# Overflow passes of a mixture of experts: nested instead of in sequence, count read one expert earlier, last scatters in four banks

## The diff under test

The three conditional passes stood one behind the other, each under its own condition `over > o`; now pass `o + 1` stands inside the body of pass `o`, on all four engines that have them. TensorE, ScalarE and VectorE read `over` between the seventh and the eighth expert's job instead of behind the eighth (the queue of SyncE did so already). The four scatters of the last result go to banks 0 to 3 instead of 6 and 7 in turn, and wait for the last users of those banks instead of for a free turn of banks 6 and 7.

```diff
--- before.py
+++ after.py
@@ -511,12 +511,17 @@
             over = sp_.value_load(jobs[0:1, 0:1], min_val=0, max_val=OVER_MAX)
             job(EXPERTS - 1, EXPERTS - 1,
                 lambda: sp_.value_load(jobs[0:1, 1:2], min_val=0, max_val=EXPERTS - 1))
-            for o in range(OVER_MAX):
-                with sp_.If(over > o):
-                    expert = sp_.value_load(jobs[0:1, 1 + o:2 + o], min_val=0, max_val=EXPERTS - 1)
-                    job(EXPERTS + o, expert,
-                        lambda: sp_.value_load(jobs[0:1, 2 + o:3 + o], min_val=0, max_val=EXPERTS - 1))
-                sp_.nop()
+
+            def passes(o):
+                if o < OVER_MAX:
+                    with sp_.If(over > o):
+                        expert = sp_.value_load(jobs[0:1, 1 + o:2 + o], min_val=0, max_val=EXPERTS - 1)
+                        job(EXPERTS + o, expert,
+                            lambda: sp_.value_load(jobs[0:1, 2 + o:3 + o], min_val=0, max_val=EXPERTS - 1))
+                        passes(o + 1)
+                    sp_.nop()
+
+            passes(0)
             for t in range(TT):
                 sp_.wait_ge(out_ready, t + 1)
                 sp_.dma_start(out[t * P:(t + 1) * P, :], acc[:, t, :]).then_inc(out_landed, 16)
@@ -768,13 +773,19 @@
                 act.wait_ge(unit_used, NJ * j + (N0 + NJ + NJ * h))
                 nc.scalar.activation(y_sb[:, :], ps[:, 4:6, :].rearrange("p b c -> p (b c)"), ACT.Copy).then_inc(y_ready, 1)
 
-            for e in range(EXPERTS):
+            for e in range(EXPERTS - 1):
                 job(e - e % 2, e % 2)
             over = act.value_load(jobs[0:1, 0:1], min_val=0, max_val=OVER_MAX)
-            for o in range(OVER_MAX):
-                with act.If(over > o):
-                    job(EXPERTS + o - o % 2, o % 2)
-                act.nop()
+            job(EXPERTS - 2, 1)
+
+            def passes(o):
+                if o < OVER_MAX:
+                    with act.If(over > o):
+                        job(EXPERTS + o - o % 2, o % 2)
+                        passes(o + 1)
+                    act.nop()
+
+            passes(0)
             normalise(5, acc)
 
 
@@ -1273,11 +1284,11 @@
             link(nc.vector.reciprocal(gate_w[:, 0, :], idx))
             link(tt(gate_w[:, 1, :], ex, gate_w[:, 0, :], ALU.mult))
 
-            def add_out(q, r, turn_):
+            def add_out(q, r, turn_, bank):
 
                 dve.wait_ge(misc_filled, FIRST + r + 1 + turn_)
                 piece = acc[:, q // 2, 512 * (q % 2):512 * (q % 2) + 512]
-                tt(piece, ps[:, 6 + r % 2, :], piece, ALU.add).then_inc(misc_free[r % 2], 1)
+                tt(piece, ps[:, bank, :], piece, ALU.add).then_inc(misc_free[r % 2], 1)
 
             def job(j, steps):
                 order.turns = steps * j
@@ -1292,7 +1303,7 @@
                         for r in rounds_at.get(n + 1, ()):
                             what, q = rounds[r][:2]
                             if what == "out":
-                                add_out(q, r, NR * j)
+                                add_out(q, r, NR * j, 6 + r % 2)
                             elif what == "turn":
                                 dve.wait_ge(het_hi, q + 1 + FE_CHUNKS * j)
                                 tt(het[:, q % 2, 1, :, :], ps[:, 6 + r % 2, :].rearrange("p (k s) -> p k s", s=P),
@@ -1311,22 +1322,27 @@
             JOB_STEPS = 7
             before = order.n
             for e in range(EXPERTS):
+                if e == EXPERTS - 1:
+                    over = dve.value_load(jobs[0:1, 0:1], min_val=0, max_val=OVER_MAX)
                 order.n = before
                 job(e, JOB_STEPS)
                 assert order.n - before == JOB_STEPS, order.n - before
-            order.n = before
-            over = dve.value_load(jobs[0:1, 0:1], min_val=0, max_val=OVER_MAX)
-            for o in range(OVER_MAX):
-                with dve.If(over > o):
-                    order.n = before
-                    job(EXPERTS + o, JOB_STEPS)
-                dve.nop()
+
+            def passes(o):
+                if o < OVER_MAX:
+                    with dve.If(over > o):
+                        order.n = before
+                        job(EXPERTS + o, JOB_STEPS)
+                        passes(o + 1)
+                    dve.nop()
+
+            passes(0)
 
             order.sem, order.n, order.turns = dve_tail, 0, 0
             def arrived(t):
 
                 for r in (2 * t, 2 * t + 1):
-                    add_out(r, r, over * NR + EXPERTS * NR)
+                    add_out(r, r, over * NR + EXPERTS * NR, r)
                 for b in range(2):
                     dve.wait_ge(misc_free[b], over * (NR // 2) + (FIRST // 2 + NR // 2 * EXPERTS + t + 1))
 
@@ -1751,9 +1767,9 @@
                                   start=(t == 0), stop=(t == TT - 1), skip_group_check=True)
                 last.then_inc(misc_filled, 1)
 
-            def scatter(r, q):
-
-                return mm(ps[:, 6 + r % 2, :], gsel_t[:, q // 2, :], y_sb[:, 512 * (q % 2):512 * (q % 2) + 512], start=True, stop=True)
+            def scatter(bank, q):
+
+                return mm(ps[:, bank, :], gsel_t[:, q // 2, :], y_sb[:, 512 * (q % 2):512 * (q % 2) + 512], start=True, stop=True)
 
             pe.wait_ge(xts_ready, 1)
             pe.wait_ge(sel_ready, TT)
@@ -1775,7 +1791,7 @@
                         if what == "out":
                             if q == 0:
                                 pe.wait_ge(y_ready, j + (1 + h))
-                            scatter(r, q).then_inc(misc_filled, 1)
+                            scatter(6 + r % 2, q).then_inc(misc_filled, 1)
                         elif what == "in":
                             if q == 0:
                                 pe.wait_ge(sel_ready, TT * j + (TT * h + 2 * TT))
@@ -1820,16 +1836,23 @@
                             products(4 * i + n, 2 * (c % 2) + (kind == "w3"), lambda k: xe[:, h, 0, k, :], lambda k: xe[:, h, 1, k, :],
                                      2 * n, n == 0, n == 3)
 
-            for e in range(EXPERTS):
+            for e in range(EXPERTS - 1):
                 job(e - e % 2, e % 2)
             over = pe.value_load(jobs[0:1, 0:1], min_val=0, max_val=OVER_MAX)
-            for o in range(OVER_MAX):
-                with pe.If(over > o):
-                    job(EXPERTS + o - o % 2, o % 2)
-                pe.nop()
+            job(EXPERTS - 2, 1)
+
+            def passes(o):
+                if o < OVER_MAX:
+                    with pe.If(over > o):
+                        job(EXPERTS + o - o % 2, o % 2)
+                        passes(o + 1)
+                    pe.nop()
+
+            passes(0)
             pe.wait_ge(y_ready, over + (1 + EXPERTS))
+            pe.wait_ge(w1_free, over * FE_CHUNKS + (1 + FE_CHUNKS * EXPERTS))
+            pe.wait_ge(w3_free, over * FE_CHUNKS + (1 + FE_CHUNKS * EXPERTS))
             for r in range(4):
-                pe.wait_ge(misc_free[r % 2], over * (NR // 2) + (FIRST // 2 + r // 2 + NR // 2 * EXPERTS))
                 scatter(r, r).then_inc(misc_filled, 1)
```

## What the kernel has to compute

```python
def swiglu_ffn(x, w1, w3, w2):
    return (jax.nn.silu(x @ w1) * (x @ w3)) @ w2

def moe_ffn(x, router, w1, w3, w2):
    ...
    top_val, top_idx = lax.top_k(logits, TOP_K)          # 2 of 8
    top_w = jax.nn.softmax(top_val, axis=-1)
    gates = jnp.sum(jax.nn.one_hot(top_idx, N_EXPERTS, dtype=jnp.float32)
                    * top_w[..., None], axis=1).astype(x.dtype)
    out = jnp.zeros_like(xt)
    for e in range(N_EXPERTS):
        out = out + gates[:, e:e + 1] * swiglu_ffn(xt, w1[e], w3[e], w2[e])
    return out.reshape(bsz, seq, d)

def reference(x, mem, ...):
    for l in range(DEPTH):                               # DEPTH = 2
        y = hybrid_mixer(...)
        x = layer_norm(ALPHA * x + y, ln_mix_g[l], ln_mix_b[l])
        y = cross_attention(...)
        x = layer_norm(ALPHA * x + y, ln_xa_g[l], ln_xa_b[l])
        if l % 2 == 0:
            y = swiglu_ffn(x, ffn_w1[l // 2], ffn_w3[l // 2], ffn_w2[l // 2])
        else:
            y = moe_ffn(x, moe_router[l // 2], moe_w1[l // 2], moe_w3[l // 2], moe_w2[l // 2])
        x = layer_norm(ALPHA * x + y, ln_ffn_g[l], ln_ffn_b[l])
    return x
```

## Baseline

| | |
|---|---|
| time, median of 3 | 1878.89 us (1877.92 to 1880.38) |
| time of the profiled execution | 1878.74 us |
| its span | 1876.9 us |
| TensorE busy | 1783.6 us (95%) |
| VectorE busy | 1501.1 us (80%) |
| ScalarE busy | 1122.7 us (60%) |
| HBM read | 478.48 MB |
| mean granted clock of TensorE | 0.972 |

### Profiler output for the unedited kernel

The page is one execution under the profiler, slowest core; times in us unless marked ns, Lnnn a source line. Parts: engine busy times, 40 slices in busy tenths (PEclk is TensorE's granted clock), DMA queues, the critical chain, the costliest instruction groups (busy, mean ns, idle before and its releaser), DMA issues.

```text
span 1876.9 us, 25344 instructions
## 1 busy us (share of the span) xinstructions
PE 1783.6 (95%) x9906; PEld 1515.8 (81%) x9906; DVE 1501.1 (80%) x1733; ACT 1122.7 (60%) x1215; POOL 159.0 (8%) x205
## 2 busy tenths in 40 slices
PE   7898989999999998779999999999999999999995
PEld 7887887999899898667878878878788788787783
DVE  7987746695568685569898898898988988988985
ACT  5332444434343445357777777777777777777773
POOL 3300000891004000000000000000000000000000
PEclk9998989999999999979999999999999999999997
DMA  8442543756544454349999999999999999999993
GB/s 301 136 157 81 167 157 107 243 173 199 183 137 131 155 184 157 91 138 338 344 345 346 349 337 350 353 331 353 348 339 345 351 338 353 338 349 352 331 353 118
DMA packets 246714, 481.41 MB, mean 257 GB/s; under 512 B 14784, under 2 KB 16848, under 8 KB 246448
## 3 DMA queue, kind: packets, MB, share of 16 engines
q1 hardware_dynamic: 243408, 468.25, 72.5%
q0 software_dynamic: 2752, 9.24, 1.4%
q10 hardware_dynamic: 416, 2.10, 0.3%
HBM read 478.48 MB, written 1.05 MB: 255 GB/s over the span
## 4 chain that ended last, share of the span: by engine, by line
PE 87%; DVE 8%; ACT 2%; issue 2%; DMA 1%; SPq 0%; POOLq 0%; POOL 0%; DVEq 0%; ACTq 0%
PE ps L1799 17%; PE ps L1798 17%; PE ps L1802 17%; PE ps L1445 6%; PE ps L1446 6%; PE ps L1450 6%; PE ps L1463 3%; PE ps L1464 3%; PE ps L1468 3%; DVE w_lo L792 2%; PE ps L1750 2%; PE ps L1756 2%; PE ps L1791 1%; PE ps L1538 1%; PE ps L1673 1%
## 5 line engine op out<-in xcount | busy, mean ns | idle before, releaser
L792 DVE TENSOR_TENSOR w_lo<-raw,w_hi 128x1024 fp32r<-128x1024 f32 x889 | 1097.3, 1257 | 262.4 <-ACT w_hi L535 144.8
L747 ACT ACTIVATE w_hi<-raw 128x1024 fp32r<-128x1024 f32 x672 | 705.2, 1062 | 178.4 <-PE ps L1802 177.0
L535 ACT ACTIVATE w_hi<-raw 128x1024 fp32r<-128x1024 f32 x217 | 228.0, 1057 | 292.6 <-PE ps L1450 199.7
L1798 PE MATMUL ps<-w_hi,xe 128*128 128x512 f32 x896 | 369.8, 413 | 0.7 <-issue 0.7
L1799 PE MATMUL ps<-w_hi,xe 128*128 128x512 f32 x896 | 355.7, 397 | 0.0
L1802 PE MATMUL ps<-w_lo,xe 128*128 128x512 f32 x896 | 282.5, 396 | 0.0
L1445 PE MATMUL ps<-xs,w_hi 128*128 128x256 f32 x1024 | 259.7, 290 | 22.5 <-DVE xs L1047 9.7
L1446 PE MATMUL ps<-xs,w_hi 128*128 128x256 f32 x1024 | 256.8, 287 | 0.0
L1445 PEld LDWEIGHTS ps<-xs,w_hi 128*128 128x128 f32 x1024 | 201.2, 196 | 26.3 <-DVE xs L1047 10.6
L1799 PEld LDWEIGHTS ps<-w_hi,xe 128*128 128x128 f32 x896 | 169.2, 189 | 42.7 <-issue 5.7
L1798 PEld LDWEIGHTS ps<-w_hi,xe 128*128 128x128 f32 x896 | 169.2, 189 | 42.3 <-issue 6.6
(11 more groups left out here) (362 smaller groups left out, 1899.0 us busy)
## 6 DMA issues: line engine op xcount, KB each, us to landing
raw<-in_moe_w SPq DMA_DIRECT2D x675, 512.0 KB, 5.3
raw<-in_ffn_w SPq DMA_DIRECT2D x66, 512.0 KB, 4.2
raw<-in_w_in SPq DMA_DIRECT2D x48, 512.0 KB, 4.1
raw<-in_xa_wv SPq DMA_DIRECT2D x16, 512.0 KB, 3.6
raw<-in_xa_wk SPq DMA_DIRECT2D x16, 512.0 KB, 4.3
raw<-in_w_out SPq DMA_DIRECT2D x16, 512.0 KB, 3.7
raw<-in_xa_wq SPq DMA_DIRECT2D x16, 512.0 KB, 4.3
raw<-in_xa_wo SPq DMA_DIRECT2D x16, 512.0 KB, 4.4
```

The costliest lines, as they stand in the source:

```text
L535: nc.scalar.activation(w_hi[:, n % SPLIT, :], raw[:, n % RAW, :], ACT.Copy).then_inc(hi_ready, 1)
L747: nc.scalar.activation(w_hi[:, m % SPLIT, :], raw[:, m % RAW, :], ACT.Copy).then_inc(hi_ready, 1)
L792: tt(w_lo[:, n % SPLIT, :], raw[:, n % RAW, :], w_hi[:, n % SPLIT, :].bitcast(F32), ALU.subtract).then_inc(lo_ready, 1)
L1798: mm(ps[:, bank, :], x_hi(k0 + i), wh[:, i, :], start=(first_ and i == 0), stop=False, skip_group_check=True)
```

## A guess before measuring

TensorE was taken to set the pace until the last 30 us, where the change acts. Savings of 8.2 + 1.0 + 0.1 less 1.7 gave 7.6 us, so 1871.3 us, range 1867.0 to 1875.8.

## Measured

Faster: a run takes 0.64% less time than it did.

The changed kernel takes 1867.62 us (median; 1866.81 to 1870.07) against 1878.7 us before in the same comparison: ratio 0.9936, 95% interval 0.9924 to 0.9948, or some 10 to 14 us less. The profiled execution took 1870.07 us, with a span of 1868.2 us.

What follows compares the result with a forecast made beforehand.

Steps and rivals of the forecast that it cites:

- The size of a skip: TensorE between last product and first scatter: 1.5 us reading, about 3 us per branch; gap 11.55 to 3.3 us, 8.2 us saved.
- Reading the count: On TensorE between the seventh and eighth expert, where it had no idle time: 1.7 us lost.
- The clock: First two scatters, 3.79 us at the lower clock level, would begin at about 1850.5 partly at full clock: 1 us saved.
- The four banks: Last scatters: at most 0.3 us, 0.1 us in the sum, as VectorE takes later results only after the first tile's statistics.
- The other side: Reading the count is most of the 10.48 us; the stall moves ahead of the last expert, 1879 us; no separate chance given.

## Looking back

### Why the prediction was right in its direction and too small in its size

**The main cause.** The kernel got 10.9 us shorter behind its last expert product because TensorE skips the three overflow passes with one branch instead of three. With the nesting alone, and everything else as before, the kernel took 0.9933 of the time of before (0.9916 to 0.9949), the changed kernel 0.9936; with the nesting on TensorE alone the end of the kernel, from the last copy to `y_sb` on, took 18.8 us, as in the changed kernel, against 29.7 us before. The other two parts of the change, the early reading and the four banks, add nothing that can be seen. The 10.48 us that the chain of waits called "issue" were nearly all time in which TensorE jumped over bodies that never run.

**The size of a skip: the step that failed.** The prediction split TensorE's idle time between its last expert product and the first scatter (the gap) into 1.5 us for reading the count and 3 us for each skip, and so expected the gap to shrink from 11.55 to 3.3 us, 8.2 us saved. It shrank to 1.30 us, 10.25 us saved. (By its own shares, 1.5 us and two skips of 3 us, it should have counted 7.5 us.) With the third body emptied and its condition kept, the gap was 6.60 us: a skip over a full body costs 4.95 us more than one over an empty body. Two skips fewer are 9.9 us, nearly all that was saved. The skip that is left is almost hidden: with one skip and a late reading the gap was 1.41 us, in the changed kernel 1.30 us, and with no passes in the program, where only the copy of the result is waited for, 1.11 us.

Three skips of 4.95 us make 14.9 us, more than the gap ever was. So, if each costs the same, at least 3.3 us of the first one passed while TensorE still worked on the last products, where the prediction let the branch begin only at the last product's end. TensorE's instruction packets agree: before, two of them start at about 1842.5 and 1846 us, while TensorE is busy until 1847.2 us, and in the kernel without passes none starts there. That the first skip costs as much as the others was not measured by itself.

**What the skip waits for.** It is paid for landing far off: the condition was the same over the emptied body. With the jumps go packets of 16 KB in TensorE's instruction queue. The whole kernel before has 85 of them, 82 with the third body emptied, 81 with one skip and a late reading, 80 in the changed kernel and 78 with no passes. In TensorE's idle time before, they start at about 1849, 1854 and 1859 us, 5 us apart like the skips, and the last of them just behind the first scatter. The Trainium skill, page "Runtime: NRT & Kernel Launch", section "Instruction fetch mechanics", has the rule: "A taken branch whose target isn't in the current 2-page window forces a DMA fetch of the target page before execution can continue". By that rule a full body costs a fetch and an empty one none, and the runs agree: one full body fewer took away 4.95 us and three packets. The Trainium skill, page "Advanced Engine Details and Errata", section "Control Flow Timing", gives a compare-and-branch about 108 ns. As an estimate by that page three of them are 0.3 us, and the run with the emptied body agrees that the branch itself is no part of the 5 us. That the packets are what TensorE waits for, and not merely what comes with the jump, is inferred: no run took the fetch away and kept the distance. A packet took 1.5 us on average, so even two in a row are some 3 us of the 5 us; what the rest goes to stays open.

**Reading the count: wrong in sign and size.** The prediction charged 1.7 us for reading it between the seventh and eighth expert, where TensorE has no idle time. It also priced the reading at 1.5 us in one place and 1.7 us in the other. It cost nothing: the products of the two experts follow one another every 0.23 us across the boundary, and the eight experts take 895.4 us from the first result's copy to the last before and after. Read early with the passes in sequence, the kernel ran at 0.9996 of the time of before (0.9987 to 1.0006), with a gap of 10.65 instead of 11.55 us; with the passes nested, a late reading shows by 0.1 to 0.2 us at most (gaps of 1.41 and 1.51 against 1.30 us). This charge (1.7 us) and the part of the gap that the small skip left out (2.0 us) are what made the forecast of 7.6 us come out under the measured 11 us.

**The clock: right mechanism, partly taken back.** Before, the granted clock fell to 0.50 (the lower level, 1.2 GHz) in the long gap, after TensorE had stood idle since 1847.2 us, and the first two scatters took 3.79 us. Now it is 1.00 (2.4 GHz) right through them, and the products follow every 0.43 us. From the first scatter to the first tile's statistics it took 1863.33 - 1858.72 = 4.61 us and takes 1854.64 - 1850.68 = 3.96 us: 0.65 us saved, where 1 us was forecast. It could have been 1.8 us: with no passes in the program it took 2.82 us (1849.80 - 1846.98). The difference of 1.1 us is a wait that was hidden before: VectorE's own skip, after which its first addition begins 3.81 us after the start of its last piece of the last expert (`w_lo`). One skip or three make little difference there (3.94 and 4.15 us with a late reading). Its bodies are much shorter: in 140 us of the last two experts VectorE has 127 instructions in the profile, and TensorE 627 products and 626 weight loads. That this is why its skips are cheap is likely, but no run shows it.

**The four banks: a side matter, as forecast.** The sum counted 0.1 us, at most 0.3 us, since VectorE takes the third result only behind the first tile's statistics. With two banks put back the third scatter waits 0.73 us, and the end of the kernel from the last copy on took 18.1 against 18.8 us, no loss. A gain of 0.1 us is too small to be told from one trace.

**The other side.** The rival was that reading the count and not skipping is most of the gap. Moving the reading alone took 0.9 of the 11.55 us of TensorE's idle time, so it falls.

**The sum as measured**, from the last copy's start: copy to first scatter 1858.72 - 1847.21 = 11.51 us before and 1850.68 - 1849.41 = 1.27 us after, 10.24 us saved; scatters and first additions 0.65 us; the rest of the normalising 0. Together 10.9 us, against a timed difference of 11 us.

### What to carry to other kernels

Count the bodies that are skipped one behind the other on the engine with the longest code, and nest conditions that imply one another: each optional body that never ran still cost TensorE 5 us to jump over, except where the jump lay under other work. "issue" on the critical path with only instruction queues moving bytes is the sign of it in a profile. To size such a pause, empty one body and keep its condition; sharing a gap out by guess among its parts was what went wrong here.

### What the runs showed of the hardware that was not expected

- A jump over a full pass body cost TensorE 4.95 us more than one over an empty body (its idle time fell from 11.55 to 6.60 us), and two jumps fewer went with four instruction packets of 16 KB fewer (85 to 81, and 84 to 80).
- With three skips in sequence VectorE's next operation began 4.15 us after the start of its last one, with one skip 3.94 us: the skips didn't add up. The same single skip gave 3.81 and 3.10 us in two other kernels.
- A register read from a tile, in a stage where TensorE is busy 140.00 of 140.00 us, left no idle time behind in TensorE.
